# The second layer's branch products in three fp32r passes instead of one f32 product

## The chip, the cores and the metric

One core of one Trainium2 chip runs the whole kernel. The metric is the device time of one execution in microseconds (us). The profile names the engines PE (TensorE matmul), PEld (its weight loads), DVE (VectorE), ACT (ScalarE), POOL (GpSimd) and SP (the queue that issues most DMAs).

## The reference, cut to what matters

Two layers over 256 latent tokens and 256 context tokens of width 1024. In each layer three token mixers work on one input projection: A is neighbourhood attention, B is pooling over several windows, C is windowed attention with grouped keys. Their outputs (512 columns each) are merged:

```python
def merge_branches(ya, yb, yc, gate_logits, w_branch, w_out):
    ga, gb, gc = jnp.split(jax.nn.sigmoid(gate_logits), N_BRANCHES, axis=-1)
    m = ga * (ya @ w_branch[0]) + gb * (yb @ w_branch[1]) + gc * (yc @ w_branch[2])
    return m @ w_out
```

Then follows a mixture of 32 experts with a gated residual. In the last layer the context stream is needed only for keys and values, so queries, gates, the merge and the experts run over 256 columns, where the first layer has 512.

## The kernel before

Everything lies transposed: features on the 128 partitions, tokens along the free axis. A matmul therefore has a weight block of 128x128 as its stationary operand and 512 token columns (first layer) or 256 (second layer) streaming.

**Two ways to multiply.** `product` computes in three fp32r passes for each 128x128 block: high half of the weights times high half of the rows, high times low, low times high. For that, each weight item of up to eight blocks is first split: ACT copies it rounded into `w_hi` (`round_item`, L954), then DVE subtracts that from the loaded weights and leaves the rest in their own slot as `w_lo` (`leave_item`, L1250). `w_hi` has two buffers, taken in turn in the order of `split_order`. So item i can only be rounded once the products of item i-2 are done (`ws_release` says which signal that is), while PE works on item i-1. Only when both steps are done may PE start item i (`product` waits for `w_lo_set`). The other way is a plain f32 matmul on the unsplit operands; the second layer's branch products (L707) use it, and each such matmul of 256 columns is recorded as two instructions.

**The mixer** is one list, `mixer_jobs(l)`, that every engine walks in the same order. Per attention head it holds `qk` (scores on PE, then a softmax on DVE, ACT and DVE: L1351 to L1375), the pending `pv` of the two heads before, one or two `tile` jobs (products of the input projection; ACT copies the result and rounds the weights two items ahead, DVE leaves their rest), `tr` (transposes on PE, L645; copies by ACT L1041 and DVE L1381). The pooling product (`pool`, L676) comes in the last head of A. In the first layer there are also `ys` jobs: ACT rounds a 128-row chunk of a mixer's output into `ys_hi` (L1061), DVE leaves the rest in place (L1390).

**The merge stage** follows: for each of 8 blocks n of output features, PE makes the last gate's product (`g2`, 24 matmuls), then the three branch products, in the first layer by items `wb 0` (branches A and B, 24 matmuls) and `wb 8` (branch C, 12 matmuls), in the second by 12 f32 matmuls. ACT makes the tanh of the gate (L1079), DVE multiplies and adds (L1415 to L1418), and the sum is split in its turn (L1072, L1398). Then come 8 products with `w_out` (`wo`), the second norm (L564, L724) and the router. SP may load the first experts' weights only after the last `wo` product.

**Weights** come by SP into six slots of `ws`; a slot is loaded again when the item six before it is done.

Of the kernel before, what the change touches and what calls it, by code (L numbers as in the profile page):

```python
# [18 lines left out]
F32 = mybir.dt.float32  # L19
# [66 lines left out]
def mixer_jobs(l):  # L86
# [14 lines left out]
    for kind in ("c", "a"):  # L101
        heads = [(s, h) for s in (("x", "z") if both else ("x",)) for h in range(HEADS)]
        for i, (s, h) in enumerate(heads):
# [3 lines left out]
            if pending:  # L107
                jobs.append(pending)
                if both and pending[:3] == ("pv", "a", "z"):
                    jobs.append(("ys", 0, pending[3]))  # L110
                pending = None
            if both and kind == "a" and 0 <= i - 11 < 4:
                jobs.append(("ys", 2, i - 11))
            jobs += here[:1]
# [12 lines left out]
    jobs.append(pending)  # L127
    if both:
        jobs += [("ys", 0, 3)] + [("ys", 1, k) for k in range(4)]
    return jobs  # L130


def hybrid_block(nc, t, out, counts=None):
# [4 lines left out]
    with ctx:  # L138
# [213 lines left out]
        def ws_release(l, job):  # L352

            if job[0] == "tile":
                return g["tile_done"], (l, job[1], job[2])
            if job[0] == "pool":
                return g["pool_done"], (l, 3)
            if job[0] == "g2":
                return g["gate_done"], (l, job[1])
            if job[0] == "wb" and job[1] == 0 and l == 0:  # L360
                return g["branches_ab"], (l, job[2])
            if job[0] == "wb":
                return g["branch_done"], (l, job[2])
            return g["out_done"], (l, job[1])
# [99 lines left out]
        def _(pe):  # L464
# [115 lines left out]
            for l in range(DEPTH):  # L580
# [102 lines left out]
                pe.wait_ge(g["pv_copied"].sem, g["pv_copied"].at(l, "a", "z" if l == 0 else "x", 3))  # L683
                ys = (aq, u, cq)
                for n in range(KC):
# [4 lines left out]
                    for b in range(3):  # L690
                        if l == 0:
                            if n == 0:
                                for k in range(4):
                                    pe.wait_ge(g["ys_lo_set"].sem, g["ys_lo_set"].at(b, k))
                            if b == 0 and n >= 2:
                                pe.wait_ge(g["merged"].sem, g["merged"].at(l, n - 2))
                            mm = product(l, ("wb", 0 if b < 2 else 8, n), 2 + 3 * (n % 2) + b, w_all, ys_hi, ys_lo[b],
                                         rows=range(4, 8) if b == 1 else range(4), hi_at=4 * b)
                            if b == 1:
                                mm.then_inc(g["branches_ab"].sem, g["branches_ab"].tick(l, n))  # L700
                            continue
# [4 lines left out]
                        for k in range(4):  # L706
# [189 lines left out]
        def _(act):  # L896
# [77 lines left out]
            for l in range(DEPTH):  # L974
# [12 lines left out]
                for j in mixer_jobs(l):  # L987
# [65 lines left out]
                    elif j[0] == "ys":  # L1053
                        b, k = j[1:]
                        if b == 0:
                            act.wait_ge(g["pv_copied"].sem, g["pv_copied"].at(l, "a", "z", k))
                        elif b == 1:
                            act.wait_ge(g["pool_copied"].sem, g["pool_copied"].at(l, k))
                        else:
                            act.wait_ge(g["pv_copied"].sem, g["pv_copied"].at(l, "c", "z", k))  # L1060
                        nc.scalar.activation(ys_hi[:, 4 * b + k, :], (aq, u, cq)[b][:, k, :], ACT.Copy) \  # L1061
                            .then_inc(g["ys_hi_set"].sem, g["ys_hi_set"].tick(b, k))
                    elif j[0] == "pool":
# [11 lines left out]
                for n in range(KC):  # L1075
                    act.wait_ge(g["gate_done"].sem, g["gate_done"].at(l, n))
                    if n >= 2:
                        act.wait_ge(g["merged"].sem, g["merged"].at(l, n - 2))
                    nc.scalar.activation(aux[:, n % 2, 0:w_all], ps[:, tile_banks[(l, "g2", n)], 0:w_all], ACT.Tanh, scale=0.5) \  # L1079
                        .then_inc(g["gate_tanh"].sem, g["gate_tanh"].tick(l, n))  # L1080
                    if l == 0:
                        round_weights(l, ("g2", n))
                        round_weights(l, ("wb", 0, n))
                        if n:
                            round_merged(n - 1)
                        if n < KC - 1:
                            round_weights(l, ("wb", 8, n))
                        continue
# [118 lines left out]
        def _(dve):  # L1207
# [32 lines left out]
            def leave_weights(l, job, ahead=2):  # L1240

                i = split_at[(l, job)] + ahead
                if i < len(split_order) and split_order[i][0] == l and (l == 0 or split_order[i][1] != ("g2", 1) or job[0] == "g2"):
                    leave_item(i)
# [57 lines left out]
            for l in range(DEPTH):  # L1302
# [12 lines left out]
                for j in mixer_jobs(l):  # L1315
# [71 lines left out]
                    elif j[0] == "ys":  # L1387
                        b, k = j[1:]
                        dve.wait_ge(g["ys_hi_set"].sem, g["ys_hi_set"].at(b, k))
                        v.tensor_tensor(ys_lo[b][:, k, :], (aq, u, cq)[b][:, k, :], ys_hi[:, 4 * b + k, :].bitcast(F32), ALU.subtract) \  # L1390
                            .then_inc(g["ys_lo_set"].sem, g["ys_lo_set"].tick(b, k))
                if l == 0:
# [8 lines left out]
                for n in range(KC):  # L1401
                    if l == 0:
                        leave_weights(l, ("g2", n))
                        leave_weights(l, ("wb", 0, n))
                        if n < KC - 1:
                            leave_weights(l, ("wb", 8, n))
                    else:
                        leave_weights(l, ("g2", n), 1)
                    dve.wait_ge(g["branch_done"].sem, g["branch_done"].at(l, n))
# [12 lines left out]
                leave_merged(KC - 1)  # L1422
                leave_weights(l, *((("wo", 0), 1) if l else (("wb", 8, KC - 1), 2)))
                for n in range(KC):
# [354 lines left out]
```

## Time and profile before

| what | value |
|---|---|
| median of 3 runs | 2076.69 us (2074.48 to 2077.18) |
| the profiled execution, its own time | 2072.25 us |
| its span from first to last instruction | 2070.5 us |
| PE busy | 1857.5 us, 90% |
| second layer's mixer, up to its merge stage | 1189.4 to 1411.6 us |
| second layer's merge stage | 1411.65 to 1475.96 us |
| second layer's output products | 1475.96 to 1504.1 us |

A timeline row has the start, the length, the engine and line, the output and inputs by name, and in brackets how long the engine had been idle and whose work ended that. Matmuls overlap, so the pace of a run of them is the distance between starts, not the length of one.

### The profile page before, as it was taken

What the parts mean: (1) busy time and instruction counts of PE and PEld (TensorE: products, weight loads), DVE (VectorE), ACT (ScalarE), POOL (GpSimd) and SP (SyncE); (2) the same over time, 40 slices, a digit from 0 to 9 for tenths busy, and PEclk for the clock granted to TensorE, in tenths of its full rate; (3) what the DMA queues carried; (4) which work ended last, traced back from release to release, by engine and by line L of the source; (5) the groups of instructions that cost most, each with busy time, mean ns of one, the idle gap of its engine ahead of it and who ended that gap; (6) DMA issues with size and microseconds to landing.
All of it is one profiled execution on the core that took longest, in us unless ns stands there. A gap on an engine that the chain in (4) does not pass through costs nothing.

```text
span 2070.5 us, 27926 instructions
## 1 busy us (share of the span) xinstructions
PE 1857.5 (90%) x9715; PEld 996.6 (48%) x9716; DVE 685.1 (33%) x1467; ACT 514.7 (25%) x1051; POOL 153.4 (7%) x190
## 2 busy tenths in 40 slices
PE   6999999899979999977999499889978999988985
PEld 3766656678733333322333387678933233322323
DVE  4464374445341111111111565573431111111112
ACT  4344444422231110100101364442220101110111
POOL 0062040000000000000000215220000000000000
PEclk9999999999989999998999799999999999999997
DMA  8356565123159999975999233334387989999992
GB/s 306 128 209 218 204 224 188 50 88 97 51 244 376 421 421 421 421 289 221 419 421 416 87 119 96 98 92 133 128 334 312 421 358 421 421 421 420 421 421 100
DMA packets 96042, 550.47 MB, mean 266 GB/s; under 512 B 14162, under 2 KB 15650, under 8 KB 42724
## 3 DMA queue, kind: packets, MB, share of 16 engines
q1 hardware_dynamic: 83108, 526.89, 64.2%
q0 software_dynamic: 4224, 11.35, 1.9%
q10 hardware_dynamic: 8640, 11.28, 1.5%
q8 instruction: 46, 0.75, 0.1%
q14 instruction: 24, 0.20, 0.0%
HBM read 537.15 MB, written 12.32 MB: 265 GB/s over the span
## 4 chain that ended last, share of the span: by engine, by line
PE 71%; DMA 12%; DVE 7%; ACT 4%; issue 3%; SPq 1%; ACTq 0%; DVEq 0%; POOL 0%; POOLq 0%
PE ps L773 18%; DMA moe<-in_w_exp_gate_up_dram 9%; PE ps L485 8%; PE ps L758 8%; PE ps L785 7%; PE ps L487 7%; PE ps L486 7%; PE ps L707 2%; PE ps L663 2%; PE ps L634 2%; PE ps L765 1%; DMA moe<-in_w_mod_dram 1%; PE ps L645 1%; PE ps L543 1%; DVE w_lo L1250 1%
## 5 line engine op out<-in xcount | busy, mean ns | idle before, releaser
L773 PE MATMUL ps<-moe,ht 128*64 128x512 f32 x2048 | 451.4, 593 | 22.3 <-DMA moe<-in_w_exp_gate_up_dram 22.3
L773 PEld LDWEIGHTS ps<-moe,ht 128*64 128x64 f32 x2048 | 150.0, 137 | 316.3 <-issue 292.1
L1552 DVE TENSOR_TENSOR arena<-aux,ps 128x256 f32<-128x256 f32 x64 | 27.0, 421 | 687.3 <-ACT aux L1142 687.3
L485 PE MATMUL ps<-ht_hi,w_hi 128*128 128x512 f32 (+1 forms) x704 | 252.6, 359 | 1.6 <-ACT arena L1049 1.6
L486 PE MATMUL ps<-ht_lo,w_hi 128*128 128x512 f32 (+1 forms) x704 | 243.7, 346 | 0.0
L487 PE MATMUL ps<-ht_hi,w_lo 128*128 128x512 f32 (+1 forms) x704 | 243.7, 346 | 0.0
L785 PE MATMUL ps<-moe,arena 128*64 128x512 f32 x1024 | 231.4, 594 | 2.5 <-DVE arena L1573 2.5
L1250 DVE TENSOR_TENSOR w_lo<-ws,w_hi 128x1024 fp32r<-128x1024 f32 (+1 forms) x122 | 148.2, 1218 | 227.8 <-ACT w_hi L954 227.8
L758 PE MATMUL ps<-arena,ht 128*64 128x512 f32 x816 | 211.0, 627 | 4.4 <-DVE ht L1505 4.4
L954 ACT ACTIVATE w_hi<-ws 128x1024 fp32r<-128x1024 f32 (+1 forms) x122 | 125.3, 1027 | 188.2 <-PE ps L487 151.0
L485 PEld LDWEIGHTS ps<-ht_hi,w_hi 128*128 128x128 f32 x704 | 133.1, 189 | 43.4 <-issue 23.6
L1165 ACT ACTIVATE arena<-ps 128x512 f32<-128x512 f32 x64 | 38.2, 597 | 446.3 <-PE ps L785 446.3
L785 PEld LDWEIGHTS ps<-moe,arena 128*64 128x64 f32 x1024 | 72.0, 137 | 153.7 <-issue 123.7
L487 PEld LDWEIGHTS ps<-ht_hi,w_lo 128*128 128x128 f32 x704 | 133.2, 189 | 16.9
L486 PEld LDWEIGHTS ps<-ht_lo,w_hi 128*128 128x128 f32 x704 | 133.3, 189 | 15.2
L1682 POOL DMA_INDIRECT arena<-y_rows,dest x12 | 12.6, 1046 | 1516.9 <-ACTq L1177 1509.4
L1142 ACT ACT_TABLE_LOAD x32 | 41.1, 1283 | 245.2 <-PE ps L773 245.2
L758 PEld LDWEIGHTS ps<-arena,ht 128*64 128x64 f32 x816 | 48.4, 139 | 71.8 <-issue 69.4
L1142 ACT ACTIVATE aux<-ps 128x256 f32<-128x256 f32 x64 | 24.5, 383 | 207.1 <-PE ps L773 206.8
L1513 DVE COPY ht<-ps 128x512 f32<-128x512 f32 x66 | 45.7, 692 | 71.7 <-issue 36.3
L1510 DVE COPY ht<-ps 128x512 f32<-128x512 f32 x68 | 47.0, 692 | 59.2 <-PE ps L758 59.2
L765 PE MATMUL ps<-ident,ht 128*128 128x128 f32 x264 | 44.2, 291 | 24.4 <-issue 22.8
(236 smaller groups left out, 2035.2 us busy)
## 6 DMA issues: line engine op xcount, KB each, us to landing
moe<-in_w_exp_gate_up_dram SPq DMA_DIRECT2D x256, 1024.0 KB, 13.0
moe<-in_w_exp_down_dram SPq DMA_DIRECT2D x128, 1024.0 KB, 15.9
ws<-in_w_in_dram SPq DMA_DIRECT2D x92, 512.0 KB, 4.1
moe<-in_w_mod_dram SPq DMA_DIRECT2D x29, 1536.0 KB, 6.8
y_rows<-arena ACTq DMA_DIRECT2D x164, 64.0 KB, 5.6
ws<-in_w_branch_dram SPq DMA_DIRECT2D x16, 512.0 KB, 3.5
ws<-in_w_out_dram SPq DMA_DIRECT2D x16, 512.0 KB, 3.4
arena<-in_w_mod_dram SPq DMA_DIRECT2D x3, 1536.0 KB, 20.2
```

What stands on the lines that cost most here:

```text
L485: pe.matmul(ps[:, bank, 0:cols], w[:, k, :], a_hi, start=(i == 0), stop=False)
L486: pe.matmul(ps[:, bank, 0:cols], w[:, k, :], a_lo, start=False, stop=False)
L487: mm = pe.matmul(ps[:, bank, 0:cols], w_lo[:, slot, k, :], a_hi, start=False, stop=(k == rows[-1]))
L758: mm = pe.matmul(ps[BLK * j:BLK * j + BLK, 0, :], picks[:, tile, :], hr[:, tile, 512 * j:512 * j + 512], start=(tile == 0), stop=(tile == ...
L765: mm = pe.transpose(ps[:, 7, c * P:(c + 1) * P], xs[:, c * P:(c + 1) * P], ident[:, :])
L773: mm = pe.matmul(ps[BLK * j:BLK * j + BLK, bank, :].rearrange("p (g n) -> p g n", g=2), x[:, at:at + BLK], w[:, k, 512 * j:512 * j + 512]. ...
L785: mm = pe.matmul(ps[BLK * j:BLK * j + BLK, bank, :], src[:, k % 2, BLK * (k // 2):BLK * (k // 2) + BLK], w[:, k, 512 * j:512 * j + 512], s ...
L954: nc.scalar.activation(high_part(i)[:, 0:m], ws[:, slot, 0:m, :], ACT.Copy) \
L1142: nc.scalar.activation(act_g[s], ps[:, 2 + s, 0:256], ACT.Silu).then_inc(g["silu_done"].sem, 1)
L1250: v.tensor_tensor(w_lo[:, ws_slots[item], 0:m], ws[:, ws_slots[item], 0:m, :], high_part(i)[:, 0:m].bitcast(F32), ALU.subtract).then_inc(g ...
L1510: v.tensor_copy(xs, ps[:, 0, :]).then_inc(g["xs_copied"].sem, 1)
L1513: v.tensor_copy(xg[i], ps[:, 7, :]).then_inc(g["xt_copied"].sem, 1)
```

## The change

The second layer's branch products now go through `product`, as the first layer's do: 36 fp32r matmuls per block n in place of 12 f32 ones. The `wb` items of both layers are split; the second layer gets its twelve `ys` jobs; and the special cases that kept the second layer's look-ahead at one item in the merge stage are gone.

```diff
@@ mixer_jobs
-                if both and pending[:3] == ("pv", "a", "z"):
+                if pending[:3] == ("pv", "a", "z" if both else "x"):
                     jobs.append(("ys", 0, pending[3]))
...
-            if both and kind == "a" and 0 <= i - 11 < 4:
-                jobs.append(("ys", 2, i - 11))
+            turned = i - (11 if both else 2)
+            if kind == "a" and 0 <= turned < 4:
+                jobs.append(("ys", 2, turned))
...
-    if both:
-        jobs += [("ys", 0, 3)] + [("ys", 1, k) for k in range(4)]
+    jobs += [("ys", 0, 3)] + [("ys", 1, k) for k in range(4)]
@@ split_order, ws_release
-                if j[0] in ("tile", "g2", "wo") or (j[0] == "wb" and l == 0):
+                if j[0] in ("tile", "g2", "wb", "wo"):
...
-            if job[0] == "wb" and job[1] == 0 and l == 0:
+            if job[0] == "wb" and job[1] == 0:
                 return g["branches_ab"], (l, job[2])
@@ PE, merge stage
-                        if b != 1:
-                            w = weights(l, ("wb", 0 if b == 0 else 8, n))
+                        if n == 0:
+                            for k in range(4):
+                                pe.wait_ge(g["ys_lo_set"].sem, g["ys_lo_set"].at(l, b, k))
                         if b == 0 and n >= 2:
                             pe.wait_ge(g["merged"].sem, g["merged"].at(l, n - 2))
-                        for k in range(4):
-                            mm = pe.matmul(ps[:, 2 + 3 * (n % 2) + b, 0:w_all], w[:, (4 * b + k) % 8, :], ys[b][:, k, 0:w_all],
-                                           start=(k == 0), stop=(k == 3))
+                        mm = product(l, ("wb", 0 if b < 2 else 8, n), 2 + 3 * (n % 2) + b, w_all, ys_hi, ys_lo[b],
+                                     rows=range(4, 8) if b == 1 else range(4), hi_at=4 * b)
+                        if b == 1:
+                            mm.then_inc(g["branches_ab"].sem, g["branches_ab"].tick(l, n))
@@ ACT, merge stage (DVE likewise with leave_weights)
-                    round_weights(l, ("g2", n), 1)
+                    round_weights(l, ("g2", n))
+                    round_weights(l, ("wb", 0, n))
                     if n:
                         round_merged(n - 1)
+                    if n < KC - 1:
+                        round_weights(l, ("wb", 8, n))
                 round_merged(KC - 1)
-                round_weights(l, *((("wo", 0), 1) if l else (("wb", 8, KC - 1), 2)))
+                round_weights(l, ("wb", 8, KC - 1))
@@ round_weights, leave_weights
-                if i < len(split_order) and split_order[i][0] == l and (l == 0 or split_order[i][1] != ("g2", 1) or job[0] == "g2"):
+                if i < len(split_order) and split_order[i][0] == l:
```

On DVE the three `leave_weights` calls of block n stand ahead of its merge, as in the first layer. The `ys` jobs work on 256 columns in the second layer; their signals now carry the layer.

## Rows read from the trace of the kernel before

**Rows 1.** The page: busy time, share and count of each engine.
```profile
PE 1857.5 (90%) x9715; PEld 996.6 (48%) x9716; DVE 685.1 (33%) x1467; ACT 514.7 (25%) x1051; POOL 153.4 (7%) x190
```

**Rows 2.** Stretches: length; busy us of PE, PEld, DVE, ACT, POOL; granted clock; DMA.
```profile
1210.00:1260.00 50.00, 46.45 (x329) 40.32 (x330) 31.40 (x70) 25.79 (x66) 23.41 (x37) 1.00 0.38 116
...
1324.90:1328.50 3.60, 3.54 (x14) 1.74 (x16) 2.78 (x3) 0.60 (x1) 0.00 (x0) 0.58 0.21 85
...
1411.60:1476.30 64.70, 64.64 (x386) 59.68 (x387) 25.36 (x49) 12.75 (x23) 0.00 (x0) 1.00 0.48 155
```

**Rows 3.** Timeline of PE, merge stage of layer two into its output products.
```profile
1411.65 0.36 PE L485 MATMUL ps<-ht_hi,w_hi 128*128 128x256 f32 x1 [0.78 <-ACT arena L1049]
1411.85 0.28 PE L486 MATMUL ps<-ht_lo,w_hi 128*128 128x256 f32 x1
...
1414.48 0.28 PE L487 MATMUL ps<-ht_hi,w_lo 128*128 128x256 f32 x1
1414.60 5.34 PE L707 MATMUL ps<-arena,ws 128*128 128x256 f32 x24
1419.59 0.47 PE L485 MATMUL ps<-ht_hi,w_hi 128*128 128x256 f32 x1
...
1475.96 0.47 PE L485 MATMUL ps<-mt_hi,w_hi 128*128 128x256 f32 x1
...
1481.16 0.36 PE L485 MATMUL ps<-mt_hi,w_hi 128*128 128x256 f32 x1 [1.22 <-DVE w_lo L1250]
```

**Rows 4.** Timeline of ACT and of DVE around the same merge stage.
```profile
1414.80 0.38 ACT L1079 ACTIVATE aux<-ps 128x256 f32<-128x256 f32 x1 [3.50 <-PE ps L487]
1415.08 1.05 ACT L954 ACTIVATE w_hi<-ws 128x1024 fp32r<-128x1024 f32 x1
...
1416.16 1.23 DVE L1250 TENSOR_TENSOR w_lo<-ws,w_hi 128x1024 fp32r<-128x1024 f32 x1 [7.37 <-ACT w_hi L954]
...
1476.35 0.42 DVE L1415 SCALAR_TENSOR_TENSOR arena<-moe,ps 128x256 f32<-128x256 f32 x1 [2.60 <-PE ps L707]
...
1479.79 1.23 DVE L1250 TENSOR_TENSOR w_lo<-ws,w_hi 128x1024 fp32r<-128x1024 f32 x1 [0.52 <-ACT w_hi L954]
1480.93 0.48 DVE L1427 SCALAR_TENSOR_TENSOR xt<-ps,half_gate,xt 128x256 f32<-128x256 f32 x1
```

**Rows 5.** First layer's merge stage: its ACT timeline, then its PE waits.
```profile
426.61 1.06 ACT L954 ACTIVATE w_hi<-ws 128x1024 fp32r<-128x1024 f32 x1 [4.38 <-PE ps L487]
429.33 1.06 ACT L954 ACTIVATE w_hi<-ws 128x1024 fp32r<-128x1024 f32 x1 [1.66 <-PE ps L487]
...
PE ps L485 <- DVE w_lo L1250: 0.6, 1, 0.6
```

**Rows 6.** Groups by shape: count, busy us and mean ns, idle before.
```profile
L1398 DVE TENSOR_TENSOR mt_lo<-arena,mt_hi 128x256 fp32r<-128x256 f32 x8 | 3.4, 419 | 0.1
```

**Rows 7.** Timeline of DVE in layer two's heads of mixer A.
```profile
1359.45 1.23 DVE L1250 TENSOR_TENSOR w_lo<-ws,w_hi 128x1024 fp32r<-128x1024 f32 x1 [0.29 <-ACT w_hi L954]
...
1369.98 3.42 DVE L1250 TENSOR_TENSOR w_lo<-ws,w_hi 128x1024 fp32r<-128x1024 f32 x2
...
1390.03 2.35 DVE L1250 TENSOR_TENSOR w_lo<-ws,w_hi 128x1024 fp32r<-128x1024 f32 x2
```

**Rows 8.** Timeline of PE in layer two's heads, C's last and A's.
```profile
1324.96 1.48 PE L645 MATMUL ps<-ident,moe 128*128 128x128 f32 x8 [2.25 <-DVE moe L1375]
...
1347.49 1.06 PE L645 MATMUL ps<-ident,moe 128*128 128x128 f32 x8 [2.71 <-DVE moe L1375]
...
1370.21 1.94 PE L645 MATMUL ps<-ident,moe 128*128 128x128 f32 x8 [3.96 <-DVE moe L1375]
...
1374.15 1.95 PE L663 MATMUL ps<-moe,arena 128*64 128x256 f32 x16 [0.39 <-DVE moe L1381]
...
1393.13 1.95 PE L663 MATMUL ps<-moe,arena 128*64 128x256 f32 x16 [0.74 <-DVE moe L1381]
...
1405.22 1.96 PE L676 MATMUL ps<-arena,ws 128*128 128x256 f32 x6 [1.44 <-ACT moe L1010]
```

More of the change, by code:

```diff
@@ L683, in _ @@
                 pe.wait_ge(g["pv_copied"].sem, g["pv_copied"].at(l, "a", "z" if l == 0 else "x", 3))
-                ys = (aq, u, cq)
                 for n in range(KC):
@@ L690, in _ @@
                     for b in range(3):
-                        if l == 0:
-                            if n == 0:
-                                for k in range(4):
[L694 to L701, printed above, removed]
-                        if b != 1:
-                            w = weights(l, ("wb", 0 if b == 0 else 8, n))
+                        if n == 0:
+                            for k in range(4):
+                                pe.wait_ge(g["ys_lo_set"].sem, g["ys_lo_set"].at(l, b, k))
                         if b == 0 and n >= 2:
                             pe.wait_ge(g["merged"].sem, g["merged"].at(l, n - 2))
-                        for k in range(4):
-                            mm = pe.matmul(ps[:, 2 + 3 * (n % 2) + b, 0:w_all], w[:, (4 * b + k) % 8, :], ys[b][:, k, 0:w_all],
-                                           start=(k == 0), stop=(k == 3))
+                        mm = product(l, ("wb", 0 if b < 2 else 8, n), 2 + 3 * (n % 2) + b, w_all, ys_hi, ys_lo[b],
+                                     rows=range(4, 8) if b == 1 else range(4), hi_at=4 * b)
+                        if b == 1:
+                            mm.then_inc(g["branches_ab"].sem, g["branches_ab"].tick(l, n))
                     mm.then_inc(g["branch_done"].sem, g["branch_done"].tick(l, n))
@@ L1055, in _ @@
                         if b == 0:
-                            act.wait_ge(g["pv_copied"].sem, g["pv_copied"].at(l, "a", "z", k))
+                            act.wait_ge(g["pv_copied"].sem, g["pv_copied"].at(l, "a", "x" if l else "z", k))
                         elif b == 1:
@@ L1059, in _ @@
                         else:
-                            act.wait_ge(g["pv_copied"].sem, g["pv_copied"].at(l, "c", "z", k))
-                        nc.scalar.activation(ys_hi[:, 4 * b + k, :], (aq, u, cq)[b][:, k, :], ACT.Copy) \
-                            .then_inc(g["ys_hi_set"].sem, g["ys_hi_set"].tick(b, k))
+                            act.wait_ge(g["pv_copied"].sem, g["pv_copied"].at(l, "c", "x" if l else "z", k))
+                        nc.scalar.activation(ys_hi[:, 4 * b + k, 0:w_all], (aq, u, cq)[b][:, k, 0:w_all], ACT.Copy) \
+                            .then_inc(g["ys_hi_set"].sem, g["ys_hi_set"].tick(l, b, k))
                     elif j[0] == "pool":
@@ L1080, in _ @@
                         .then_inc(g["gate_tanh"].sem, g["gate_tanh"].tick(l, n))
[L1081 to L1088, printed above, removed]
-                    round_weights(l, ("g2", n), 1)
+                    round_weights(l, ("g2", n))
+                    round_weights(l, ("wb", 0, n))
                     if n:
                         round_merged(n - 1)
+                    if n < KC - 1:
+                        round_weights(l, ("wb", 8, n))
                 round_merged(KC - 1)
-                round_weights(l, *((("wo", 0), 1) if l else (("wb", 8, KC - 1), 2)))
+                round_weights(l, ("wb", 8, KC - 1))
                 squares(l, "n2")
@@ L1242, in leave_weights @@
                 i = split_at[(l, job)] + ahead
-                if i < len(split_order) and split_order[i][0] == l and (l == 0 or split_order[i][1] != ("g2", 1) or job[0] == "g2"):
+                if i < len(split_order) and split_order[i][0] == l:
                     leave_item(i)
@@ L1388, in _ @@
                         b, k = j[1:]
-                        dve.wait_ge(g["ys_hi_set"].sem, g["ys_hi_set"].at(b, k))
-                        v.tensor_tensor(ys_lo[b][:, k, :], (aq, u, cq)[b][:, k, :], ys_hi[:, 4 * b + k, :].bitcast(F32), ALU.subtract) \
-                            .then_inc(g["ys_lo_set"].sem, g["ys_lo_set"].tick(b, k))
+                        dve.wait_ge(g["ys_hi_set"].sem, g["ys_hi_set"].at(l, b, k))
+                        v.tensor_tensor(ys_lo[b][:, k, 0:w_all], (aq, u, cq)[b][:, k, 0:w_all], ys_hi[:, 4 * b + k, 0:w_all].bitcast(F32),
+                                        ALU.subtract).then_inc(g["ys_lo_set"].sem, g["ys_lo_set"].tick(l, b, k))
                 if l == 0:
@@ L1401, in _ @@
                 for n in range(KC):
[L1402 to L1408, printed above, removed]
+                    leave_weights(l, ("g2", n))
+                    leave_weights(l, ("wb", 0, n))
+                    if n < KC - 1:
+                        leave_weights(l, ("wb", 8, n))
                     dve.wait_ge(g["branch_done"].sem, g["branch_done"].at(l, n))
@@ L1422, in _ @@
                 leave_merged(KC - 1)
-                leave_weights(l, *((("wo", 0), 1) if l else (("wb", 8, KC - 1), 2)))
+                leave_weights(l, ("wb", 8, KC - 1))
                 for n in range(KC):
```

## The prediction, made before the changed kernel ran

> **What bounds the kernel now.** I read the page first: PE is busy 90% of the span [rows 1], so the question in every stage is whether PE is fed. The change touches two stages, and their answers differ, so I looked at stretches next. In the second layer's merge stage PE is busy 64.64 of 64.70 us at full clock, while DVE and ACT are mostly idle, 25.36 and 12.75 us [rows 2]. Here time is the number of matmuls times their pace, and the slack lies in the other two engines. In the heads of mixer A ahead of it, the timeline shows PE waiting in some heads for the softmax (3.96 us in head 3) or for the copy of the transposed probabilities [rows 8]; there DVE's list of work sets the time, and anything put into that list can be felt. After the merge stage the experts' weights are loaded only after the last output product, so whatever the changed stages gain or lose moves all that follows by as much.
>
> **What is removed.** The merge stage runs from 1411.65 to 1475.96, so 64.31 us for eight blocks [rows 3]. In a block the f32 branch products take 4.99 us from their first start to the next gate product's (1414.60 to 1419.59) for 24 recorded instructions, two for each of 12 matmuls.
>
> **What is added on PE.** An fp32r matmul of 256 columns costs 0.1195 us in a stream: from the second (1411.85) to the 24th of the gate product (1414.48) there are 22 steps in 2.63 us. The first after an idle time costs 0.08 more (0.20 instead of 0.12) [rows 3]. A changed block has 24 + 36 = 60 of them, 7.17 us; eight blocks 57.4. If nothing waited, the stage would win 6.9 us.
>
> **The wait that takes its place.** But each block now uses three weight items, and `w_hi` has two buffers. The next gate item can only be rounded when `wb 0` of this block is done (`branches_ab`), and PE's only work in between is `wb 8`, 12 matmuls. From the last matmul of `wb 0` I price the chain by starts: 0.32 us until ACT begins (1414.48 to 1414.80 [rows 3, 4]), 1.08 from ACT's rounding to DVE's subtraction (1415.08 to 1416.16), and 1.37 from that subtraction's start to PE's (1479.79 to 1481.16): 2.77 us. The cover is 0.12 + 12 x 0.1195 = 1.55. PE so stands 1.22 us before each gate product of blocks 1 to 7, and with the restart each costs 1.30: 9.1 us in all. The first layer has the same order of items and does not show this, as its columns are twice as many: ACT's two successive roundings, each released by PE, lie 2.72 us apart (426.61 and 429.33), which with the last step covers the chain, and all its merge stage waits 0.6 us for `w_lo` [rows 5]. Stage: 57.4 + 0.1 + 9.1 = 66.5 against 64.3, so **+2.2 us**.
>
> Whether ACT or DVE add to this: per block DVE gets 1.23 for `wb 0` and about half, say 0.7, for `wb 8`, beside what it has; its sum is about 5.4 us against a period of 8.5. DVE leaves `wb 0` of the next block before it merges this one, but the two blocks' banks alternate, and I find the merge done some 2.5 us before `wb 0` of the next block ends. `wb 8` itself is rounded after the gate's tanh and left at about 2 us after the gate product, while `wb 0` covers 2.87. So nothing more; if DVE were 1 us later there, `wb 8` would be next to wait.
>
> **The end of the stage.** The last block's merge on DVE now stands behind `leave` of `wo 0`, which becomes possible only 0.32 + 1.08 us after `wb 0`; DVE takes its next work 1.14 after it began (1479.79 to 1480.93). So the merge starts 2.54 - 1.55 = 0.99 us after the branches end, where now it is 0.39 (1475.96 to 1476.35) [rows 3, 4]. The second output product waits on the merge, the last `mt_hi` and the next rounding in this order (1481.16 now), so **+0.6**. PE's wait for `wo 0` lies inside that.
>
> **The ys jobs.** A 256-column subtraction takes 0.42 us, like L1398 [rows 6], and some 0.34 of DVE's time when it stands in a row of them. On ACT the copies are about as long and lie in ACT's idle time. On DVE each stands after the softmax's scaling and ahead of the weights, the copy and the next softmax. Head 2 has two of them, 0.7 us; DVE there had 0.29 us of idle before its second subtraction [rows 7], so head 3's softmax, on which PE waits 3.96 us [rows 8], is late by 0.4. Head 3's lies ahead of the copy that the following `pv` waits for (0.39 us now), and head 5's ahead of the one with 0.74 [rows 8]: 0.34 each. Head 4's two are covered, since DVE there waits for PE's tile, and so is head 6's. The last five run after the last `pv`, under the first gate product's 2.9 us. Together **+1.1**; at least nothing (if the copies' waits have other causes), at most 7 times 0.42, 2.9.
>
> **One more rounding in the last head.** The tile before the pooling product now also rounds `wb 0` of block 0, which the old condition left out. ACT does that ahead of the tile's tanh, and PE's pooling products already wait 1.44 us for that tanh [rows 8]. The rounding is 1.05 long [rows 4], 0.95 where another instruction follows it. PE's transposes come behind the pooling, so this is **+0.95**, up to 1.1, and nothing only if the softmax were late by more; it isn't, its transposes show no wait of their own.
>
> **Sum.** 2.2 + 0.6 + 1.1 + 0.95 = +4.9 us on an execution of 2072.25 (span 2070.5 and about 1.8 around it). The median of the runs, 2076.69, is 4.4 higher than that execution; I add the difference to the median: 2081.6.
>
> **A rule on shared access.** Around head 3 POOL prepares a bias while DVE works, and a pair of weight subtractions takes 3.42 us there, 2.35 in head 5 [rows 7]. The added subtraction of head 3 falls at this place. If it is stretched by as much instead of the pair, nothing changes; if beside it, +1.1. I take nothing, because POOL's work is finite and is over before the pair ends. The Trainium skill (GPSIMD Engine Reference, Specifications) says that GpSimd shares its SBUF interfaces with VectorE and contends with DVE instructions that have two SBUF inputs, which the added subtractions have. Taken to cover all seven subtractions in heads 2 to 6 it would add some 7 x 0.4 us, 7.7 in all; but the trace has POOL idle beyond head 3.
>
> **Rivals.** (a) *The wait is covered after all*, if rounding and leaving overlap more than their starts show, or `wb 8` stands first: then the stage wins 6.9 and the total is 4.9 - 9.1 = -4.2 us, 2072.5: not slower. For it speaks only the first layer's 0.6 us [rows 5], which I explain by its width. It decides at a cost per block of 1.20 us: at less than that instead of my 1.30 the total falls below 4.15 us, 0.2% of the time, which is about what a measurement of this kernel can tell from no change. (b) *The heads hide their part*: DVE's delays vanish in PE's own work; +3.8, 2080.5, no measurable change. (c) *A low-clock spell in the last head*: PE's idle time ahead of the pooling products grows from 1.44 to 2.4 us. After 2.25 idle the transposes took 1.48 us, after 2.71 only 1.06 [rows 8], so such a gap sometimes brings the lower of the two levels (1.2 for 2.4 GHz). A spell is 3.6 us at a granted 0.58 [rows 2], 3.6 x 0.42 = 1.5 us lost: 2083.1. (d) *The clock falls in the merge stage*, for seven gaps of 1.3 us among 7.2 of work. The stretch in mixer C's heads with PE busy 46.45 of 50 us, gaps of a similar share, shows 1.00 [rows 2], which speaks against; with a spell in each of seven blocks it would be 7 x 1.5 = 10.5 more, 2092. The Trainium skill (TensorE: Matmul & The Clock Gate, A second HAM failure mode: psum-queue depth-cycling) warns that short idle times between groups of matmuls can make the clock go up and down; the row agrees so far as it shows none.
>
> **How the numbers follow.** My forecast, 0.55, at 2081.6 with its own range 2079.5 to 2084 (the ys jobs between 0 and 2.9, a noise of the medians of about 1.3); (a) 0.13, (b) 0.15, (c) 0.12, (d) 0.05. The forecast is 4.9 us over before and the bound 4.15, so I count three quarters of it as slower: slower 0.41 + 0.12 + 0.05 = 0.58; same 0.14 + 0.15 + half of (a) 0.06 = 0.35; faster 0.07. The range, 2077.5 to 2086, takes in (b) and (c) and leaves out (a) and (d), 0.18.
>
> **What would show it.** In the profile after: gate product (L485) of blocks 1 to 7 with 1.1 to 1.3 us idle released by DVE `w_lo` L1250, about 8.5 us from one gate product to the next (8.05 now); the first merge instruction after the last block about 1.0 us behind PE; PE idle 2.4 instead of 1.44 ahead of the pooling; head 3's wait near 4.4. The prediction is wrong if those gate waits are under 1 us, if `wb 8` waits too, or if the granted clock of the merge stage is under 1.00.

## The result, and the profile after

The changed kernel takes 2083.43 us (median of 11 runs, 2078.54 to 2084.68), the kernel before 2075.98 (11 runs, 2073.93 to 2080.17). The medians lie 7.45 us apart; the ratio is 1.0038 with a 95% interval of 1.0029 to 1.0046, which is 7.9 us slower (6.0 to 9.6). Forecast were 2081.6 us, a range of 2077.5 to 2086, and slower as the likeliest sign. The forecast stood on a median before of 2076.69 (3 runs) and added 4.9 us to it.

The second layer's merge stage first. This is PE's timeline of the changed kernel in its first two blocks; its lines answer to [rows 3].

```profile
1415.60 0.36 PE L485 MATMUL ps<-ht_hi,w_hi 128*128 128x256 f32 x1 [0.78 <-ACT arena L1039]
...
1421.31 0.28 PE L487 MATMUL ps<-ys_hi,w_lo 128*128 128x256 f32 x1
...
1422.75 0.28 PE L487 MATMUL ps<-ys_hi,w_lo 128*128 128x256 f32 x1
1424.15 0.35 PE L485 MATMUL ps<-ht_hi,w_hi 128*128 128x256 f32 x1 [1.13 <-DVE w_lo L1235]
...
1432.71 0.35 PE L485 MATMUL ps<-ht_hi,w_hi 128*128 128x256 f32 x1 [1.13 <-DVE w_lo L1235]
```

All 60 matmuls of the first block start within 7.15 us (1415.60 to 1422.75), and then PE stands idle until DVE has left the rest of the next gate item. From one gate product to the next it is 8.55 us, in all seven steps (8.54 to 8.56). The same chain on ACT and on DVE, with the lines that answer to [rows 4]:

```profile
1421.69 1.06 ACT L944 ACTIVATE w_hi<-ws 128x1024 fp32r<-128x1024 f32 x1 [2.04 <-PE ps L487]
...
1422.78 1.23 DVE L1235 TENSOR_TENSOR w_lo<-ws,w_hi 128x1024 fp32r<-128x1024 f32 x1 [2.41 <-ACT w_hi L944]
...
1482.64 1.23 DVE L1235 TENSOR_TENSOR w_lo<-ws,w_hi 128x1024 fp32r<-128x1024 f32 x1 [2.41 <-ACT w_hi L944]
1483.78 0.41 DVE L1397 SCALAR_TENSOR_TENSOR arena<-moe,ps 128x256 f32<-128x256 f32 x1
```

Read it as a relay: the last matmul of `wb 0` starts at 1421.31, ACT at 1421.69, DVE at 1422.78, PE at 1424.15. Neither ACT nor DVE is busy before its turn; ACT has waited 2.04 us for PE, DVE 2.41 for ACT. Three engines wait for one another here, and none is overloaded. The last two rows are the end of the stage: the branches' last matmul starts at 1482.60, DVE leaves the rest of the first output item at 1482.64 and merges the last block from 1483.78 on, about 1.06 us after the branches' end at 1482.72, where about 1.0 was forecast.

PE's waits in the merge stage and the output products' start (line waited for: us in all, times, longest):

```profile
PE ps L485 <- DVE w_lo L1235: 9.1, 8, 1.2
PE ps L485 <- issue: 1.1, 1, 1.1
```

Seven of the eight stand before gate products (1.13 us each). The last, 1.22, stands before the second output product in the tail, as it did before the change [rows 3]. The second line, put down to no engine, stands before the first output product:

```profile
1482.60 0.28 PE L487 MATMUL ps<-ys_hi,w_lo 128*128 128x256 f32 x1
1483.96 0.36 PE L485 MATMUL ps<-mt_hi,w_hi 128*128 128x256 f32 x1 [1.08 <-issue]
```

DVE's subtraction for that item ends at 1483.87 (1482.64 + 1.23), 0.09 us before this start, so this is the same chain an eighth time. In the experiments below it stays at 1.08 us where only the gate items' chain is shortened, and is gone with the third buffer and with the short item moved.

Now the last head, the lines that answer to the last of [rows 8], and the granted clock (the column before the last two) of the stretch up to the merge stage:

```profile
1404.83 0.60 PE L676 MATMUL ps<-arena,ws 128*128 128x256 f32 x2
1407.81 2.48 PE L676 MATMUL ps<-arena,ws 128*128 128x256 f32 x6 [2.38 <-ACT moe L1000]
1410.08 1.92 PE L645 MATMUL ps<-ident,moe 128*128 128x128 f32 x8
...
1404.50:1415.60 11.10, 6.94 (x38) 4.72 (x36) 3.04 (x7) 6.27 (x18) 0.00 (x0) 0.85 0.24 72
```

The wait grew from 1.44 to 2.38 us as forecast, and behind it the same pooling products take 2.48 instead of 1.96 us and the transposes 1.92 instead of 1.04. In the stretch of the transposes the granted clock is 0.50, the lower of PE's two levels (1.2 for 2.4 GHz):

```profile
1410.00:1412.00 2.00, 2.00 (x9) 1.51 (x7) 0.00 (x0) 1.07 (x2) 0.00 (x0) 0.50 0.28 65
```

That was rival (c).

The heads before it, first on PE,

```profile
1371.19 1.61 PE L645 MATMUL ps<-ident,moe 128*128 128x128 f32 x8 [4.27 <-DVE moe L1360]
...
1375.47 1.91 PE L663 MATMUL ps<-moe,arena 128*64 128x256 f32 x15 [0.66 <-DVE moe L1366]
...
1394.78 1.95 PE L663 MATMUL ps<-moe,arena 128*64 128x256 f32 x16 [1.08 <-DVE moe L1366]
```

then on DVE, with what POOL did during head 3's added subtraction:

```profile
1358.63 0.75 DVE L1375 TENSOR_TENSOR y_lo<-arena,ys_hi 128x256 fp32r<-128x256 f32 x2
...
1370.96 1.48 DVE L1375 TENSOR_TENSOR y_lo<-arena,ys_hi 128x256 fp32r<-128x256 f32 x1
1372.37 2.35 DVE L1235 TENSOR_TENSOR w_lo<-ws,w_hi 128x1024 fp32r<-128x1024 f32 x2
...
1370.84 1.33 POOL L1655 TENSOR_TENSOR aux<-aux,colneg 128x512 f32<-128x512 f32 x1
```

The three waits are longer by 0.31, 0.27 and 0.34 us than in [rows 8]. In head 3 the added subtraction takes 1.48 us instead of 0.4, and the pair behind it is back to 2.35 from the 3.42 of [rows 7].

Where the time lies, from the two timelines, in us between starts (the heads: from the scores of head 0 of A to those of head 7; the last head: from there to the first gate product; the merge stage: to the first output product; the tail: to the norm's first matmul, behind the second output product):

| stretch | before | after | difference | forecast |
|---|---|---|---|---|
| heads of A | 72.78 | 74.41 | +1.63 | +1.1 |
| last head | 12.50 | 14.80 | +2.30 | +0.95 |
| merge stage | 64.31 | 68.36 | +4.05 | with the tail +2.8 |
| tail | 8.13 | 7.55 | -0.58 | |
| sum | | | +7.40 | +4.9 |

These 7.4 us come close to the 7.45 between the medians, but that is one profile of each kernel, and in part luck: a second profile of the changed kernel has 3.3 us more in the heads alone (the table below). The two profiled executions lie further apart, 2084.61 and 2072.25. The rest arises behind the tail, above all in the experts, of which no instruction was changed. From the norm's first matmul to the end it is 586.4 us before and 591.3 after, and over all twelve profiles 585.7 to 592.5, whatever the kernel. The stretch of the second layer in which one expert has more than 64 tokens, before and then after:

```profile
1557.96:1589.34 31.38, 23.15 (x179) 8.72 (x177) 4.08 (x10) 2.92 (x5) 0.00 (x0) 0.89 0.60 239
```
```profile
1567.10:1601.30 34.20, 25.98 (x179) 9.68 (x177) 4.08 (x10) 2.92 (x5) 0.00 (x0) 0.80 0.54 213
```

The same 179 matmuls, at a granted 0.89 and 0.80. Other kernels below show one or the other in turn (31.30 at 0.89 in e3, 34.30 at 0.80 in e1), so this part is not the change's.

### The profile page after: what moved, and what is told of

Same layout as the page of the kernel before. It is cut to its first block, busy times and chain, and to the rows that moved or that the text cites. A ratio compares the mean times of both kernels' runs of the same rounds, so it can differ in the third digit from the quotient of the medians.

```text
span 2082.8 us, 28196 instructions
## 1 busy us (share of the span) xinstructions
PE 1855.6 (89%) x9811; PEld 996.2 (48%) x9812; DVE 703.5 (34%) x1495; ACT 532.1 (26%) x1079; POOL 153.5 (7%) x190
## 4 chain that ended last, share of the span: by engine, by line
PE 69%; DMA 12%; DVE 8%; ACT 5%; issue 4%; SPq 1%; ACTq 0%; DVEq 0%; POOL 0%; POOLq 0%
PE ps L763 18%; DMA moe<-in_w_exp_gate_up_dram 9%; PE ps L485 8%; PE ps L748 7%; PE ps L487 7%; PE ps L486 7%; PE ps L775 7%; PE ps L663 2%; DVE w_lo L1235 1%; PE ps L755 1%; PE ps L634 1%; DMA moe<-in_w_mod_dram 1%; ACT w_hi L944 1%; PE ps L645 1%; PE ps L543 1%
## 5 line engine op out<-in xcount | busy, mean ns | idle before, releaser
L1235 DVE TENSOR_TENSOR w_lo<-ws,w_hi 128x1024 fp32r<-128x1024 f32 (+1 forms) x138 | 162.5, 1182 | 235.7 <-ACT w_hi L944 235.6
L944 ACT ACTIVATE w_hi<-ws 128x1024 fp32r<-128x1024 f32 (+1 forms) x138 | 138.8, 1006 | 202.3 <-PE ps L487 164.8
## 6 DMA issues: line engine op xcount, KB each, us to landing
moe<-in_w_exp_gate_up_dram SPq DMA_DIRECT2D x256, 1024.0 KB, 13.2
```

The costliest lines, as they stand in the source:

```text
L944: nc.scalar.activation(high_part(i)[:, 0:m], ws[:, slot, 0:m, :], ACT.Copy) \
L1235: v.tensor_tensor(w_lo[:, ws_slots[item], 0:m], ws[:, ws_slots[item], 0:m, :], high_part(i)[:, 0:m].bitcast(F32), ALU.subtract).then_inc(g ...
```

## The experiments

Each kernel below is the changed one with an edit. Ratios are to the kernel before, measured on the same chip beside them. e1 to e4, e9 and e10 ran on one chip, e5 to e8 on another; only on the second was the changed kernel measured again (e5: 1.0043, 1.0029 to 1.0056), so for the others the comparison with it goes across chips. All were profiled, and the stretches of the table above tell more than the whole times, whose runs spread by 4 to 11 us:

| run | heads | last head | merge | tail | ratio (95%) |
|---|---|---|---|---|---|
| changed, first profile | 74.41 | 14.80 | 68.36 | 7.55 | 1.0038 (1.0029 to 1.0046) |
| e5 changed, again | 77.69 | 14.75 | 68.35 | 7.55 | 1.0043 (1.0029 to 1.0056) |
| e1 third buffer | 74.30 | 14.68 | 57.67 | 7.95 | 0.9986 (0.9977 to 0.9995) |
| e2 ys late | 73.84 | 14.81 | 68.36 | 7.55 | 1.0036 (1.0025 to 1.0048) |
| e3 rounding late | 74.75 | 12.50 | 68.35 | 7.55 | 1.0034 (1.0021 to 1.0047) |
| e4 all three | 73.33 | 12.41 | 57.66 | 7.94 | 0.9979 (0.9968 to 0.9991) |
| e6 gap filled | 77.74 | 13.45 | 68.34 | 7.56 | 1.0031 (1.0019 to 1.0043) |
| e7 C in f32 | 74.26 | 13.44 | 59.72 | 7.25 | 0.9990 (0.9981 to 0.9999) |
| e8 tail | 75.63 | 12.41 | 57.66 | 7.34 | 0.9982 (0.9973 to 0.9992) |
| e9 short item first | 77.82 | 14.37 | 69.70 | 9.45 | 1.0059 (1.0037 to 1.0081) |
| e10 in halves | 75.86 | 14.40 | 65.85 | 7.56 | 1.0024 (1.0012 to 1.0035) |

My theory is the one of the prediction: the wait before each gate product is the chain of ACT and DVE less the cover that PE's 12 matmuls give, and it exists because the high parts have two buffers. The rival: it is ACT's and DVE's amount of work, their order, or the end of a block.

**A third buffer.** It lies where the second layer's `ys_hi` has its unused columns.

```diff
+        w_third = placed("w_third", [P, KC, P], MOE_AT + 12 * 1024, F32R)
+        ys_hi1 = placed("ys_hi1", [P, 12, SEQ], MOE_AT, F32R)
...
+        def hi_buffer(i):
+            if i in firsts:
+                return 3
+            return i % 2 if i < firsts[1] else (i - firsts[1]) % 3
...
-                if i >= 2 and i - 2 not in firsts:
-                    last, step = ws_release(*split_order[i - 2])
+                prev = i - 2 if i in firsts else hi_user_before(i)
+                if prev is not None and prev >= 0 and prev not in firsts:
+                    last, step = ws_release(*split_order[prev])
```

> The changed kernel with a third buffer for the high parts in the second layer (the ys high parts there packed to 256 columns to make room), so that an item's rounding waits for the item three before it. My theory: the wait before each gate product comes from the two buffers alone, so it goes: gate product to gate product 7.17 us instead of 8.55, merge stage 57.5 instead of 67, and 9.7 us less in all, about 2074, or 2 us under the kernel before. Rival: the wait is the speed of ACT and DVE in this stage (their order of work, or DVE's list): then the period stays over 8 us and the time within 3 us of 2083.

2072.36 us, ratio 0.9986. From gate product to gate product it is 7.20 us, the merge stage takes 57.67, and with the tail 10.3 us less than in the changed kernel. This kernel's merge stage, as a stretch (length; busy us of PE, PEld, DVE, ACT, POOL; granted clock):

```profile
1415.70:1473.30 57.60, 57.60 (x480) 57.60 (x481) 40.60 (x69) 25.67 (x43) 0.00 (x0) 1.00 0.57 174
```

All 480 matmuls without a gap, with about the same work on DVE (40.60 us) and ACT (25.67) as in the changed kernel's stage (39.75 and 27.29 in the last rows below). The amount of work was never the matter; the theory stands, and of the rival the amount of work falls here, the place in the block with the next experiment.

**The order of the items.** If the wait follows the short item, it can be moved. The signals that release the buffers move with the items.

```diff
-                for b0, m in ((0, 8), (8, 4)):
+                for b0, m in (((8, 4), (0, 8)) if l else ((0, 8), (8, 4))):
...
-                    for b in range(3):
+                    for b in ((2, 0, 1) if l else (0, 1, 2)):
```

> The changed kernel with the second layer's branch items in the order wb 8, wb 0 in each block, so that the short item (12 matmuls) lies ahead of the long one and not ahead of the next gate item. My theory: PE waits for whatever item follows the short one, since its release is the end of the item before the short one; so the waits leave the gate products (0 us there) and stand before the wb 0 products, in all eight blocks, and longer by the tanh that ACT does first: 0.38 + 0.28 + 1.08 + 1.37 - 1.55 = 1.5 to 1.6 us each; gate product to gate product 8.8 us, whole about 1.5 us over the changed kernel. Rival: the wait belongs to the gate item or to the end of a block (DVE's merge): then it stays before the gate products, 8.55 us from one to the next.

2087.8 us, ratio 1.0059. PE's timeline and waits of this kernel:

```profile
1423.27 0.35 PE L485 MATMUL ps<-ys_hi,w_hi 128*128 128x256 f32 x1 [1.34 <-DVE w_lo L1235]
...
1431.93 0.39 PE L485 MATMUL ps<-ys_hi,w_hi 128*128 128x256 f32 x1 [1.25 <-DVE w_lo L1235]
```
```profile
PE ps L485 <- DVE w_lo L1235: 10.0, 8, 1.3
```

The wait now ends at a product of `ys_hi`, so before `wb 0`, eight times; none is left before a gate product. It is 8.70 us a block where I had said 8.8: the wait is 1.24 to 1.34, not 1.5 to 1.6. The stage is 1.34 us longer, about as expected. The whole is 4.4 us over the changed kernel's 2083.4 where I had said 1.5. In this profile the tail is longer by 1.9 us too, and the heads by 3.4 than in the changed kernel's first profile. The tail is mostly the clock. PE's start of the second output product, and the stretch from there to the norm:

```profile
1492.09 0.36 PE L485 MATMUL ps<-mt_hi,w_hi 128*128 128x256 f32 x1 [1.22 <-DVE w_lo L1235]
...
1492.09:1496.54 4.45, 4.45 (x24) 4.45 (x25) 1.48 (x2) 1.37 (x2) 0.00 (x0) 0.62 0.33 114
```

The same 24 matmuls take 2.93 us in the changed kernel, at a granted 1.00, so 1.52 of the 1.9 us are a spell at the lower clock. The other 0.38 comes from where the stage ends. In the changed kernel PE waits 1.08 us before the first output product, and the last block's merge begins 0.18 us ahead of that product; here PE does not wait, and the merge begins 0.20 us behind it, so more of the wait for the merge falls into the tail.

**A shorter chain.** The gate items are rounded (ACT, shown) and left (DVE, likewise) in two halves.

```diff
+                a = 0
+                if item[0] and item[1][0] == "g2":
+                    nc.scalar.activation(high_part(i)[:, 0:4], ws[:, slot, 0:4, :], ACT.Copy) \
+                        .then_inc(g["w_hi_set"].sem, g["w_hi_set"].tick(*item, "half"))
+                    a = 4
```

> The changed kernel with the second layer's gate items rounded and left in two halves of four blocks each, so that DVE starts on the first half while ACT rounds the second; PE still waits for the whole item. My theory: the wait is the length of the chain less the cover, so a shorter chain gives it back one for one: ACT 0.62 then DVE 0.69 and 0.69 overlapped to about 0.6 apart, 0.38 + 0.6 + 0.65 + 0.6 + 0.25 = 2.5 instead of 2.84 us; each of seven waits falls from 1.13 to about 0.8, gate product to gate product 8.2 us, and the whole is 2.3 us less than the changed kernel. Rival: something other than this chain (the loading of the slot, the semaphores) sets the wait: then it stays at 1.13 or grows by the extra instructions.

2079.55 us, ratio 1.0024. PE's first wait in this kernel's stage, and its ACT and DVE at the same place:

```profile
1426.84 0.36 PE L485 MATMUL ps<-ht_hi,w_hi 128*128 128x256 f32 x1 [0.77 <-DVE w_lo L1246]
```
```profile
1424.73 0.63 ACT L946 ACTIVATE w_hi<-ws 128x512 fp32r<-128x512 f32 x1 [2.04 <-PE ps L487]
...
1425.40 0.69 DVE L1242 TENSOR_TENSOR w_lo<-ws,w_hi 128x512 fp32r<-128x512 f32 x1 [1.98 <-ACT w_hi L946]
```

0.77 instead of 1.13 us, 8.19 instead of 8.55 for a block, the stage shorter by 2.5 us. The chain, from the last matmul of `wb 0` to PE's start, lost 0.36 us (2.48 for 2.84, 2.5 forecast) and the wait lost 0.36. The output items were not halved, and the wait before the first output product is still 1.08.

**Fewer split items.** Branch C goes back to a plain f32 product, and its items and its four `ys` jobs are no longer split and rounded.

```diff
+                        if l and b == 2:
+                            w = weights(l, ("wb", 8, n))
+                            for k in range(4):
+                                mm = pe.matmul(ps[:, 2 + 3 * (n % 2) + b, 0:w_all], w[:, k, :], cq[:, k, 0:w_all],
+                                               start=(k == 0), stop=(k == 3))
+                            continue
```

> The changed kernel with branch C left as an f32 product, its items and rows unsplit, so that the merge stage has two split items for each block and PE's work between an item's release and its need is 24 fp32r and 8 f32 instructions, not 12 fp32r. My theory: no gate product waits; gate product to gate product 24 + 24 steps of 0.1195 and 8 of 0.213 = 7.44 us instead of 8.55, so 8.9 us less than the changed kernel in the stage's eight blocks and its end, 1 to 2 us more in heads without branch C's four ys jobs, together about 10, which is 2 to 3 us under the kernel before. Rival: the mixing of f32 and fp32r products, or the two-buffer rule itself, costs PE something of its own: the period stays at 8 us or more and the time over that of before.

2072.07 us, ratio 0.9990, and 7.48 us a block (7.44 forecast). Stage and tail together take 8.94 us less than in the changed kernel, as expected (8.9); the 1 to 2 us expected from the heads do not show beside the first profile (74.26 against 74.41). PE's slower product costs less than the wait it removes: with two items to a block, two buffers suffice.

**The ys jobs at the end.**

```diff
-            turned = i - (11 if both else 2)
-            if kind == "a" and 0 <= turned < 4:
+            turned = i - 11
+            if both and kind == "a" and 0 <= turned < 4:
...
+    if not both:
+        jobs += [("ys", 2, k) for k in range(4)]
```

> The changed kernel with the second layer's ys jobs of branch C and of pair 0 of branch A moved behind the last pv, where the first gate product runs. My theory: in heads 2, 3 and 5 they delay the softmax or the copy that PE waits for, so 1.1 us (as forecast) to 1.5 us (as read from the two traces up to the last head's scores) come back, about 2082. Rival: PE's own work covers them and the heads' loss is chance of the clock: no change, 2083.4.

2081.28 us, ratio 1.0036. The whole time does not tell this from the changed kernel. The heads are 0.57 us shorter (73.84), and in this profile head 4 to head 5 took 13.46 us where the kernel before took 10.77; the spells of single heads are larger than what is sought, so the forecast of 1.1 us was neither borne out nor refuted by this sum. From head 6 to head 7, where no spell came, the scores lie 7.90 us apart before, 8.23 with the jobs and 7.90 with them moved: there a job costs 0.33, the 0.34 that I had priced.

**The rounding behind the pooling.**

```diff
-                        if kind in ("u", "aq", "ak", "g"):
+                        if kind in ("u", "aq", "ak", "g") and not (l and j[1:] == ("g", 15)):
                             round_weights(l, j)
...
+                        if l and kind == "a" and h == HEADS - 1:
+                            round_weights(l, ("tile", "g", 15))
```

> The changed kernel with the rounding (and the leaving) of the first branch item moved behind the copies of the last head's transposes, away from the pooling. My theory: the wait ahead of the pooling falls from 2.4 to 1.44 us (0.95 back) and with it goes the low-clock spell that follows it (1.35 more): 2.3 us less, about 2081. Rival: the spell is chance and not tied to the longer wait, or the moved rounding delays the last pv: then 1 us or less comes back.

2080.06 us, ratio 1.0034: in the whole time the 2.3 us can't be told from nothing. The last head took 12.50 us, to a hundredth what it took before the change, so all 2.30 us came back. PE in this kernel:

```profile
1407.26 1.96 PE L676 MATMUL ps<-arena,ws 128*128 128x256 f32 x6 [1.43 <-ACT moe L1000]
1409.06 1.04 PE L645 MATMUL ps<-ident,moe 128*128 128x128 f32 x8
```

**The gap filled.** The wait stays and PE does useless work in it.

```diff
                         for gr in range(4):
+                            if l and gr == 1:
+                                claim(7)
+                                for _ in range(12):
+                                    pe.transpose(misc[:, 0:P], ident[:, :], ident[:, :])
                             bank = next_tile_bank(l, "pool", gr)
```

> The changed kernel itself once more, on the same chip as the next three, so that they can be compared with it directly. All theories: 1.0038 of the kernel before, within the 0.1% of the interval, about 7.5 us over it; the last head from its scores to the first gate product 14.8 us, as in the profile already seen, if the low-clock spell there is tied to the 2.4 us wait.

> The changed kernel with twelve transposes of the identity matrix into an unused bank, results read by nobody, in PE's 2.4 us wait ahead of the pooling products (about 1.6 us of work). My theory: the idle time brings the lower clock, so with the wait mostly filled the spell stays away: the last head takes 13.45 instead of 14.8 us, and the whole 1.35 us less than the changed kernel, though no wait was taken away. Rival: the spell comes from something else (what PE did before, or chance): the head stays at 14.8 and the time at the changed kernel's.

2081.66 us against 2083.41 for the changed kernel on the same chip, ratios 1.0031 and 1.0043, whose intervals overlap. The last head took 13.45 us, exactly the forecast. PE in it:

```profile
1407.25 1.47 PE L677 MATMUL ps<-ident 128*128 128x128 f32 x12
1409.79 1.96 PE L680 MATMUL ps<-arena,ws 128*128 128x256 f32 x6 [1.07 <-ACT moe L1004]
1411.59 1.04 PE L645 MATMUL ps<-ident,moe 128*128 128x128 f32 x8
```

With less idle time there was no spell. But a gap of the full length does not always bring one: in the kernel with C in f32 the same wait stood, and the pace held.

```profile
1409.21 1.96 PE L676 MATMUL ps<-arena,ws 128*128 128x256 f32 x6 [2.38 <-ACT moe L1006]
1411.01 1.04 PE L645 MATMUL ps<-ident,moe 128*128 128x128 f32 x8
```

And a shorter gap can bring one: in e9 and e10 PE waited 1.95 and 2.02 us there.

```profile
1409.60 2.48 PE L676 MATMUL ps<-arena,ws 128*128 128x256 f32 x6 [1.95 <-ACT moe L1000]
```

Over all twelve profiles, this wait was 1.95 to 2.38 us long in seven, with a spell behind it in six (pooling products 2.45 us or more), and at most 1.44 us in five, never with a spell. So the idle time makes the spell likely and not certain, and e6 alone, one profile, would not have shown it.

**All together, and the tail.** First the three edits in one kernel, then with the second output item rounded inside the last block:

```diff
-                    if n < KC - 1:
+                    if n < KC - 1 or l:
                         round_weights(l, ("wb", 8, n))
```

> The three edits together. My theory: they touch separate waits, so they add: 9.7 + 1.3 + 2.3 = 13.3 us under the changed kernel, about 2070, which is 6 us (0.3%) under the kernel before. Rival: with PE no longer waiting, the next thing binds (DVE's merge, or the ys jobs at the end now late for the first branch product): then less than 11 us.

> The kernel with all three edits, and the second output item rounded and left inside the last block, ahead of the last merge, instead of behind it. My theory: the second output product now waits 1.2 us for that item; with the item early and the merge 0.75 us later, the way from the first to the second output product shortens by 0.7 us, so 0.7 less than with the three edits, a tie within what can be measured (0.9976 of before). Rival: the later merge costs more than the earlier item gives: no gain or up to 0.5 us more.

The three together: 2069.85 us, ratio 0.9979 (0.9968 to 0.9991). 2.1 thousandths under the kernel before are 4.4 us, and against the changed kernel's 1.0038 to 1.0043 it is 12 to 13 us, near the sum of the single edits' stretches (10.3 + 2.3 + 0.6 = 13.2) and the 13.3 forecast. With the tail edit, which ties with it, it is the fastest kernel of this study. The tail edit shortens the tail by 0.60 us (7.94 to 7.34; forecast 0.7) and can't be told apart in the whole time (0.9982).

## Why the prediction was right

**The wait that takes its place.** The mechanism, its place and its count were as worked out: seven waits before gate products, released by DVE's subtraction. Its size was 1.38 us more than 60 matmuls in the period, where I had 1.30: the period is 8.55 against 60 x 0.1195 = 7.17. (The profile shows 1.13 us of it as idle, counted from the modelled end of the last matmul; I had said 1.22.) The chain is 2.84 us, not 2.77, because ACT began 0.38 us after the last matmul's start (1421.31 to 1421.69) and not the 0.32 that I had read before the tanh [rows 3, 4]. Seven times 0.07, 0.5 us, is most of what stage and tail had above the forecast: +3.47 instead of +2.8. Between the two the forecast had the split wrong. An eighth wait, before the first output product, lies in the stage, which took 68.36 us instead of 66.5; I had put it under the +0.6 of the tail, and the tail became 0.58 shorter.

**The first layer as a measure.** I had taken from [rows 5] that the chain fits there. It fits with nothing to spare. These are rows of the kernel before, around the rounding at 426.61 of [rows 5]:

```profile
426.12 0.39 PE L487 MATMUL ps<-ys_hi,w_lo 128*128 128x512 f32 x1
427.70 1.23 DVE L1250 TENSOR_TENSOR w_lo<-ws,w_hi 128x1024 fp32r<-128x1024 f32 x1 [4.68 <-ACT w_hi L954]
429.08 0.47 PE L485 MATMUL ps<-ht_hi,w_hi 128*128 128x512 f32 x1
```

From the last matmul of `wb 0` to the gate product it is 2.96 us. The chain in that time is 0.49 until ACT, 1.09 until DVE and, as in the second layer, 1.37 until PE could start: 2.95. The 0.6 us of [rows 5] stand before the second output product (531.48), not before a gate product.

**The ys jobs.** Forecast +1.1; the heads grew by 1.63. The three waits I had named grew by 0.27 to 0.34 each, as priced (head 3's by 0.31 where I had 0.4), which is 0.9. For the rest I see only low-clock spells, which fall into other heads from profile to profile. The second profile of the changed kernel has 77.69 in the heads, 3.3 more than the first, with a granted clock of 0.86 from 1326 to 1400 us where the first had 0.95. Whether the jobs make such spells likelier is open. The kernel before, without the jobs, and e2, e4 and e8, with two of the seven left in the heads, have 72.78 to 75.63 us there in four profiles; the kernels with all seven have 74.30 to 77.82 in seven. The means lie 2.2 us apart, but the ranges overlap.

**Shared access.** In head 3 the added subtraction took 1.48 us, so 1.06 more than its 0.42 (POOL's instruction beside it ended at 1372.17, the subtraction at 1372.44), and the pair behind it 1.07 less than before. The stretch went from one to the other and cost nothing beside it, the case I had taken. The rule of the Trainium skill (GPSIMD Engine Reference, Specifications), contention of GpSimd with DVE instructions that have two SBUF inputs, agrees with this row.

**The last head.** Here a term was mis-sized. The longer wait came as worked out (0.94 of 0.95). What I left to rival (c), with a chance of 0.12, is what happened in both profiles of the changed kernel: a spell at the lower clock behind it, 1.36 us in the first (14.80 against the 13.44 of e7, with the same wait and no spell). The row with 2.71 us of idle and no spell behind it [rows 8] had made me hold it unlikely; the row above it, with a spell after 2.25, spoke as loudly. With it the forecast would have been 2083.1, against the 2083.43 measured. That the two lie so close is in part luck: counted as a difference it is +6.4 against 7.45, and the median of the kernel before had come down by 0.7 us with more runs.

**The clock in the merge stage.** Rival (d) fell. The stretch over the changed kernel's merge stage shows full clock with seven gaps of 1.13 us (the eighth comes behind it):

```profile
1414.86:1483.00 68.14, 59.38 (x480) 57.99 (x480) 39.75 (x69) 27.29 (x44) 0.00 (x0) 1.00 0.48 149
```

Rival (a), the covered wait, and rival (b), heads that hide their part, fell with the rows above.

## What to carry to other kernels

Before a stage gets faster products that need their operands prepared, compare the length of the preparing chain, start to start over all its engines, with the work that the consuming engine has between the release of a buffer and the need for it; the shortest item in the rotation decides, not the sum of work. Where the cover is short, one more buffer, one item fewer in the rotation or a chain in halves each gives back what it should, and the first takes all. A price that is read for one place, such as the longer wait in the last head, needs the clock's part added, with its chance, when the gap comes near the length at which the trace has already shown a spell.

## What was not expected of the hardware

- At one place in the last head a gap of 1.95 to 2.38 us in PE's work was followed by the lower clock in six of seven profiles, and one of 2.38 was not. Gaps of 1.07 to 1.44 us there, one of them with 1.5 us of useless transposes ahead of it, brought none in five. But length is not all: 1.22 us ahead of the second output product brought a spell in e9 (granted 0.62 over 4.45 us) and none in the other profiles that have it.
- The experts' long stretch of 179 matmuls took 31.38 us at a granted 0.89 in one execution and 34.20 at 0.80 in another, with no instruction different: 2.8 us by the clock alone, more than several of the effects sought here. That is why stretches of the timeline were compared and not only whole times.
- A two-input subtraction on DVE of 256 columns took 1.48 us instead of 0.4 where POOL was at work on a tile of its own. It is not alone. In the same head an addition of two columns took 2.03 us and a pair of scalings of 512 columns 2.77, where heads without POOL's work show 0.16 and 0.88:

```profile
1366.00 2.03 DVE L1352 TENSOR_TENSOR stat<-stat 128x2 f32<-128x2 f32 x1 [2.07 <-ACT moe L1018]
...
1368.27 2.77 DVE L1360 TENSOR_SCALAR moe<-moe,stat 128x512 f32<-128x512 f32 x2
```
